# Query, key and index-query projections of the second block with tokens on the partitions, and attention's heads two steps apart

**Trace summary.** How to read it: one execution, slowest core, us unless ns; L and a number is a source line. 1 busy time by engine, 2 the same in 40 slices (tenths; PEclk the granted TensorE clock), 3 DMA queues, 4 the chain that set the end, 5 groups by cost and what they waited for, 6 DMA issues and landing times.

```text
span 2708.8 us, 34833 instructions
## 1 busy us (share of the span) xinstructions
PE 2469.4 (91%) x13652; PEld 2047.3 (76%) x13652; DVE 1776.8 (66%) x2678; ACT 1297.4 (48%) x2040; POOL 981.6 (36%) x638
## 2 busy tenths in 40 slices
PE   6999899998998899999878989999998878999998
PEld 5777778876787678787667668898786766677997
DVE  4677679845876699635666565786437664666783
ACT  5455454454464544343345354565432444554663
POOL 1342446422422466333223443233233232532332
PEclk9999999998999999999888899999998988999999
DMA  5344469852354499644323235455542332244554
GB/s 179 98 121 147 163 234 331 288 152 90 109 165 153 125 333 334 217 129 125 93 86 94 80 107 156 140 158 177 160 141 85 105 91 86 77 135 150 167 158 138
DMA packets 270883, 411.77 MB, mean 152 GB/s; under 512 B 12736, under 2 KB 156224, under 8 KB 270400
## 3 DMA queue, kind: packets, MB, share of 16 engines
q1 hardware_dynamic: 256192, 356.07, 42.7%
q0 software_dynamic: 14528, 53.48, 5.5%
HBM read 408.45 MB, written 1.05 MB: 151 GB/s over the span
## 4 chain that ended last, share of the span: by engine, by line
PE 49%; DVE 29%; ACT 12%; issue 7%; POOL 2%; DMA 1%; DVEq 0%; SPq 0%; ACTq 0%; POOLq 0%
PE bank L629 49%; DVE arena L1726 6%; ACT w_hi L1185 5%; DVE w_lo L1701 5%; DVE tmp L1726 4%; DVE prob L1726 3%; DVE tmp L1718 2%; DVE probT L1726 2%; DVE arena L1718 2%; ACT prob L1188 1%; POOL arena L2415 1%; ACT L1187 1%; ACT arena L1187 1%; ACT arena_r L1187 1%; POOL w_lo L2400 1%
## 5 line engine op out<-in xcount | busy, mean ns | idle before, releaser
L629 PE MATMUL bank<-w_hi,arena_r 128*128 128x512 f32 (+1 forms) x3264 | 1046.4, 397 | 40.4 <-DVE w_lo L1701 12.0
L1185 ACT ACTIVATE w_hi<-raw 128x1024 fp32r<-128x1024 f32 (+1 forms) x672 | 692.2, 1050 | 609.6 <-PE bank L629 588.0
L1701 DVE TENSOR_TENSOR w_lo<-raw,w_hi 128x1024 fp32r<-128x1024 f32 (+1 forms) x432 | 617.5, 1442 | 555.4 <-ACT w_hi L1185 553.2
L2400 POOL TENSOR_TENSOR w_lo<-raw,w_hi 128x1024 fp32r<-128x1024 f32 (+2 forms) x240 | 592.0, 2467 | 825.1 <-ACT w_hi L1185 824.0
L629 PE MATMUL bank<-arena_r,w_hi 128*128 128x256 f32 x4288 | 807.4, 290 | 21.2 <-POOL w_lo L2400 10.3
L629 PEld LDWEIGHTS bank<-w_hi,arena_r 128*128 128x128 f32 x3264 | 622.5, 192 | 182.7 <-DVE w_lo L1701 20.9
L629 PEld LDWEIGHTS bank<-arena_r,w_hi 128*128 128x128 f32 x4288 | 685.4, 196 | 52.0 <-issue 27.0
L629 PE MATMUL bank<-w_lo,arena_r 128*128 128x512 f32 (+1 forms) x1632 | 639.4, 392 | 0.0
L629 PE MATMUL bank<-arena_r,w_lo 128*128 128x256 f32 x2144 | 614.8, 287 | 0.0
L629 PEld LDWEIGHTS bank<-arena_r,w_lo 128*128 128x128 f32 x2144 | 420.6, 196 | 0.0
L629 PEld LDWEIGHTS bank<-w_lo,arena_r 128*128 128x128 f32 x1632 | 314.1, 192 | 61.3
(11 more groups left out here) (184 smaller groups left out, 2455.7 us busy)
## 6 DMA issues: line engine op xcount, KB each, us to landing
raw<-in_w_in SPq DMA_DIRECT2D x284, 512.0 KB, 3.8
raw<-in_w_up SPq DMA_DIRECT2D x132, 512.0 KB, 4.6
arena<-in_w_ada POOLq DMA_DIRECT2D x96, 512.0 KB, 6.6
raw<-in_w_down SPq DMA_DIRECT2D x88, 512.0 KB, 4.7
raw<-in_w_gate SPq DMA_DIRECT2D x44, 512.0 KB, 5.5
raw<-in_w_out SPq DMA_DIRECT2D x32, 512.0 KB, 4.4
raw<-in_w_so SPq DMA_DIRECT2D x32, 512.0 KB, 4.3
raw<-in_w_ro SPq DMA_DIRECT2D x16, 512.0 KB, 4.0
```

Of the source, the lines that this page charges most:

```text
L629: return e.matmul(out, lhsT, rhs, start=start, stop=stop, skip_group_check=skip)
L1185: return e.activation(out, in_, func, scale=scale)
L1701: e.tensor_tensor(w_lo[u % SPLIT][:, 0:n * width], raw[u % RAW][:, 0:n * width], h.bitcast(F32), ALU.subtract).then_inc(*up("lo_by_vector" ...
L2400: e.tensor_tensor(w_lo[u % SPLIT][:, 0:n * width], raw[u % RAW][:, 0:n * width], h.bitcast(F32), ALU.subtract).then_inc(*up("lo_by_gpsimd" ...
```

**Old kernel.**

- time, median of 3: 2705.9 us (2704.77 to 2712.01)
- profiled execution: 2710.6 us, span 2708.8 us
- PE (TensorE matmul) busy: 2469.4 us, 91%
- VectorE (DVE) busy: 1776.8 us, 66%
- ScalarE (ACT) busy: 1297.4 us, 48%
- GpSimd (POOL) busy: 981.6 us, 36%
- mean granted TensorE clock: 0.954
- chain that ended last: PE 49%, DVE 29%, ACT 12%, issue 7%, POOL 2%, DMA 1%

**Reference program.**

```python
proj = h @ w_in[l]
q, k, v, iq, ik, iw, z, xbc, dt_raw, ga, gm = jnp.split(proj, SPLIT_POINTS, axis=-1)
q = apply_rope_2(rms_norm_2(q.reshape(bsz, seq, ATTN_HEADS, HEAD_DIM), q_norm_g[l]), cos, sin)
k = apply_rope_2(rms_norm_2(k.reshape(bsz, seq, ATTN_HEADS, HEAD_DIM), k_norm_g[l]), cos, sin)
iq = apply_rope_2(iq.reshape(bsz, seq, IDX_HEADS, IDX_DIM), cos, sin)
ik = apply_rope_2(ik[:, :, None, :], cos, sin)[:, :, 0, :]
...
logits = jnp.einsum("bqhd,bsd->bqhs", iqb, ik)
score = jnp.einsum("bqh,bqhs->bqs", iwb, jax.nn.relu(logits)).astype(jnp.float32) * IDX_SCALE
score = jnp.where(causal[None], score, -jnp.inf)
_, sel = lax.top_k(score, n_keep)        # 64 keys of each query
...
s = jnp.einsum("bqhd,bqkhd->bhqk", qb, kg).astype(jnp.float32) * scale
p = jax.nn.softmax(s, axis=-1).astype(v.dtype)
return jnp.einsum("bhqk,bqkhd->bqhd", p, vg)
```

**Change tried.** q, k and index queries are now made with tokens on the partitions (`TOKENS`, groups of 512 channels). The squares are taken by ScalarE and summed by a VectorE reduction; VectorE multiplies by cosine and sine tables that hold the norm's gains and are laid out by token (`head_tables`), GpSimd adds the two parts and scales them, and TensorE transposes the finished heads four tiles at a time back to channels on the partitions, from where ScalarE copies them. The index key is turned to tokens, rotated there and turned back. The order is new: index queries and key first, then q, k and v as filler beside selection, whose eight rounds are cut into pieces of two. The projections take turns over four PSUM banks there. In attention a head's probabilities are turned two steps after its scores, and its output follows one step later. Projections yield once per unit instead of once or twice per group, in every stage, and the rates of the weaves are set anew to fit.

```diff
         run(stage("norm", l, "mix2"))
-        run(stage("spread", l))
-        run(stage("linear", l, "q2"))
-        run(stage("linear", l, "k2"))
-        iq = stage("linear", l, "iq")
-        next(iq)
-        run(stage("head_rstd", l))
-        run(iq)
-        filler = chain(*[stage("linear", l, n) for n in ("v2", "z_b")])
+        run(stage("head_tables", l))
+        run(stage("linear", l, "iq"))
         run(stage("linear", l, "ik"))
-        next(filler)
+        filler = chain(*[stage("linear", l, n) for n in ("q2", "k2", "v2", "z_b")])
+        some(filler, 1)
         run(stage("index_key", l))
-        next(filler)
+        some(filler, 1)
         run(stage("index_query", l))
-        heads = stage("norm_heads", l)
-        weave(stage("select", l), (heads, 1.0), (filler, 1.0))
-        run(heads)
+        some(filler, 1)
+        run(stage("index_key_back", l))
+        some(filler, 1)
+        weave(stage("select", l), (filler, 2.1))
         run(filler)
         run(stage("linear", l, "dt"))
         filler, steps = chain(stage("linear", l, "xbc_a"), stage("linear", l, "xbc_b")), stage("time_steps", l)
-        weave(stage("attention", l), (filler, 0.4), (steps, 0.4))
+        weave(stage("attention", l), (filler, 0.8), (steps, 0.4))
         run(steps)
         run(filler)
...
-LINEARS2 = [("q2", "w_in2", C2_Q, 256, 4, D, 256), ("k2", "w_in2", C2_K, 256, 4, D, 256),
-            ("iq", "w_in2", C2_IQ, 256, 2, D, 256), ("ik", "w_in2", C2_IK, 256, 1, D, P),
+LINEARS2 = [("iq", "w_in2", C2_IQ, 512, 1, D, 512), ("ik", "w_in2", C2_IK, 256, 1, D, P),
+            ("q2", "w_in2", C2_Q, 512, 2, D, 512), ("k2", "w_in2", C2_K, 512, 2, D, 512),
             ("v2", "w_in2", C2_V, 512, 2, D, 512), ("z_b", "w_in2", C2_Z + 768, 256, 5, D, 256),
...
+HEADS_AT = {"q2": 0, "k2": 2, "v2": 4}
+
+
+def bank_set(name):
+
+    if name in ("w_ro", "w_pw", "w_out", "w_down", "w_out2", "w_down2") or name[:4] in ("gate", "val2") or (
+            name[:2] == "up"):
+        return 0, 1, 2, 3
+    return (0, 1, 2, 5) if name in ("iq", "ik", "q2", "k2", "v2", "z_b") else (0, 1, 2)
...
-            def sum_heads(l, n):
...
-            def head_rstd(l):
-                sum_heads(l, 7)
-                yield
+            def turn_heads(l, p):
+
+                for t in range(TT if p >= 0 else 0):
+                    n = 2 * p + t
+                    ready = [at("head scaled", l, n)]
+                    if p:
+                        ready.append(at("head copied", l, n - 2))
+                    else:
+                        ready.append(at("iq roped", l, t))
+                    turn(("heads turned", l, n), head_a[n % 4], banks[6 + t], 4, *ready)
 
             def index_key(l):
                 q.wait_ge(*at("ik raw", l))
-                q.wait_ge(*(at("group root", l - 1, SG - 1) if l else at("modulation", DEPTH - 1)))
-                for t in range(TT):
-                    done = e.transpose(banks[3][:, 0, t * IH:(t + 1) * IH], tmp[3][ID:ID + IH, 0, t * P:(t + 1) * P],
-                                       ident[ID:ID + IH, ID:ID + IH])
-                done.then_inc(*up("pe_index", "iw turned", l))
-                mm(banks[4][:, 0, :], cn("dup", ID), tmp[3][0:ID, 0, :], True, True)
-                mm(banks[4][:, 1, :], cn("rotdup", ID), tmp[3][0:ID, 0, :], True, True).then_inc(
-                    *up("pe_index", "ik turned", l))
+                if l == 0:
+                    q.wait_ge(*at("modulation", DEPTH - 1))
+                for t in range(TT):
+                    done = e.transpose(banks[3][:, 0, t * P:t * P + ID + IH], tmp[3][0:ID + IH, 0, t * P:(t + 1) * P],
+                                       ident[0:ID + IH, 0:ID + IH])
+                done.then_inc(*up("pe_index", "ik turned", l))
                 yield
 
             def index_query(l):
-                for j in range(2):
-                    q.wait_ge(*at("iq out", l, j))
-                    mm(banks[5 + j][:, :, :], cn("rot64"), iq[:, two(j), :], True, True).then_inc(
-                        *up("pe_index", "iq turned", l, j))
-                yield
-
-            def norm_heads(l):
...
             def select(l):
                 m = 0
...
                         if j % 2:
                             yield
-                    yield
+                    for _ in range(5):
+                        yield
 
             def attention(l):
                 nk = [P, S]
-                for i in range(AH + 2):
+                for i in range(AH + 3):
                     if i < AH:
                         h, bank = i, banks[3 + i % 2]
                         j, r0 = h // 2, 64 * (h % 2)
                         q.wait_ge(*(at("masked", l, h - 2) if h > 1 else at("index relu", l, 6 + h)))
                         q.wait_ge(*at("index relu", l, 7))
-                        q.wait_ge(*at("q2 roped", l, j // 2))
-                        q.wait_ge(*at("k2 roped", l, j // 2))
+                        for t in range(TT):
+                            q.wait_ge(*at("head copied", l, 2 * (j // 4) + t))
+                            q.wait_ge(*at("head copied", l, 4 + 2 * (j // 4) + t))
                         for t in range(TT):
                             n = nk[t]
                             done = mm(bank[:, t, 0:n], q2[r0:r0 + 64, j, t * P:(t + 1) * P], k2[r0:r0 + 64, j, 0:n],
                                       True, True)
                         done.then_inc(*up("pe_attention", "attention scores", l, h))
                         yield
-                    if 1 <= i <= AH:
-                        h = i - 1
-                        q.wait_ge(*(at("attention probT", l, h - 1) if h else at("head scaled", l, 7)))
+                    if 2 <= i < AH + 2:
+                        h = i - 2
+                        q.wait_ge(*(at("attention probT", l, h - 1) if h else at("bank read", last_in_5[l])))
                         q.wait_ge(*at("attention prob", l, h))
                         for kt in range(TT):
                             for t in range(TT):
...
                                     done = e.transpose(banks[5][:, kt, t * P:(t + 1) * P],
                                                        prob[h % 3][:, t, kt * P:(kt + 1) * P], ident)
                         done.then_inc(*up("pe_attention", "attention turned", l, h))
-                    if i >= 2:
-                        h = i - 2
+                    if i >= 3:
+                        h = i - 3
                         r0 = 64 * (h % 2)
                         if h % 2 == 0:
-                            q.wait_ge(*(at("attention o", l, h // 2 - 1) if h else at("head sines", l, 7)))
+                            q.wait_ge(*(at("attention o", l, h // 2 - 1) if h else at("head copied", l, 6)))
                         q.wait_ge(*at("v2 out", l, h // 8))
                         q.wait_ge(*at("attention probT", l, h))
...
+            def heads_squared(l, p):
+
+                name, i = (("q2", 0), ("q2", 1), ("k2", 0), ("k2", 1))[p]
+                for t in range(TT):
+                    n = 2 * p + t
+                    q.wait_ge(*(at("head sums", l, n - 2) if p else at("iq turned", l, t)))
+                    act(flat(tmp[1 + t]), result(q, l, name, i, t), ACT.Square).then_inc(
+                        *up("ac_heads", "head squares", l, n))
+
+            def heads_root(l, p):
+                for t in range(TT):
+                    n = 2 * p + t
+                    q.wait_ge(*at("head sums", l, n))
+                    act(head_ss[:, n, :], head_ss[:, n, :], ACT.Sqrt, scale=1.0 / HD, bias=eps_col).then_inc(
+                        *up("ac_heads", "head root", l, n))
+
+            def heads_copied(l, p):
+                dst = (q2, k2)[p // 2]
+                for t in range(TT):
+                    n = 2 * p + t
+                    q.wait_ge(*at("heads turned", l, n))
+                    act(dst[:, 4 * (p % 2):4 * (p % 2) + 4, toks(t)], four(banks[6 + t]), ACT.Copy).then_inc(
+                        *up("ac_heads", "head copied", l, n))
 
...
+                        elif name in HEADS_AT:
+                            p = HEADS_AT[name] + i
+                            if 1 <= p <= 4:
+                                heads_root(l, p - 1)
+                            if p >= 2:
+                                heads_copied(l, p - 2)
+                    if not whole:
                         yield
                         continue
+                    if name in ("q2", "k2"):
+                        heads_squared(l, HEADS_AT[name] + i)
...
-                for i in range(AH + 2):
+                for i in range(AH + 3):
+                    if i >= 3:
+                        h = i - 3
+                        q.wait_ge(*at("attention turned", l, h))
+                        if h > 1:
+                            q.wait_ge(*at("attention out", l, h - 2))
+                        pt = probT[h % 2]
+                        act(pt[:, 0, :], banks[5][:, 0, :], ACT.Copy)
```

(165 more changed lines are left out.)

318 lines of the change are left out of this document (135 added, 183 removed).

**Outcome.** Run time went down by 4.9%.

The changed kernel takes 2576.38 us (2568.61 to 2579.7, 4 runs) beside 2708.95 us for the kernel before in the same session; the ratio is 0.9507, 95% interval 0.9478 to 0.9535. That is 132.6 us less. The forecast was 2640 us and its range ended at 2602 us.

A forecast was written before the change was run, and what follows sets the result against it. TensorE was taken to set the pace, though not cleanly; 17 + 15 + 5 - 4 = 33 us a layer, 66 us in two, gave 2706 - 66 = 2640 us, range 2602 to 2676 us.

The forecast's parts named there:

- The small float32 products leave TensorE: Both layers: rotations, reciprocal-root spreads and sums of squares go, transposes come in; 16 to 26 us a layer saved, say 17.
- Gaps ahead of attention: Selection in pieces, with more weight units beside it, saves perhaps 5 of the 10.4 us TensorE idles before attention.
- new waits: Where index keys and queries are turned twice with one unit between, some 4 us a layer go back.
- The clock: Fewer gaps may lift TensorE's granted clock; 0 to 8 us a layer, nothing beyond that counted.
- Attention's heads two steps apart: In attention, two steps between heads hide the transposes' waits for GpSimd's probabilities and ScalarE's copies; 15 us a layer.
- The rival: VectorE's one queue delays TensorE: 64 us of new waits less 34 of removed work, 2736 us; slower given 0.04.

**Why the prediction was wrong: the direction was right, the size half.**

The measured gain was 132.6 us (2709.0 to 2576.4 us) and the forecast 66 us. The main cause is in the stretch ahead of attention (index, q, k, v, selection), which went from 182.1 to 136.3 us in one layer and from 184.6 to 139.7 us in the other, 91 of the 132.6 us. TensorE lost 35 us of busy time a layer there, most of it small float32 products, and with VectorE's and GpSimd's steps on the heads out of its way it no longer waits for them: it was busy for 169 of 182 us, partly at half clock, and is now busy for 133 of 136 at full clock. The second cause is the finer steps of the projections, some 36 us, which the prediction did not count at all.

- **The small float32 products leave TensorE (17 us a layer in the sum, net of new transposes): right mechanism, sized too low.** With products of the removed shapes put back as a load into the changed kernel, it took 2629.2 us for 2576.4, and the stretch grew by 28.6 and 28.3 us. Less the 5.9 us of the new transposes that is about 23 us a layer. The prediction had a range of 16 to 26 us and took nearly its lower end, because small matmuls' busy times hold latency that overlaps. In the load run that hardly showed: the three groups held 30.8 us by themselves, TensorE's busy time rose by 29.0 us, and the stretch by 29 us. (By its own terms, 13.5 and 10.9 us gone with at most 10.9 more for the sums of squares, less 8 for transposes, the range ran to 27.)
- **Taking such work off alone brought almost nothing.** In the kernel before, with the rotations and spreads cut to 16 columns, which takes 14 of their 24.4 us a layer off TensorE, the time fell by 8 us only (2702.7 us, ratio 0.9971), and the stretch by 1.6 and 2.1 us; TensorE's wait for VectorE's scaled heads rose from 7.4 to 15.6 us, and the granted clock of the last 60 us fell from 0.86 to 0.83. The prediction took the products' time as a gain by itself. In these two runs it was one only in the changed kernel, where VectorE's and GpSimd's steps no longer stand between TensorE's.
- **Gaps ahead of attention (5 us saved, 4 us given back to new waits, a layer): too small, and the new waits did not come.** Idle time of TensorE went from 13.2 to 2.6 us, so 10.6 us were saved and none given back. Selection in pieces accounts for some 6 us of the stretch: with the eight rounds in one piece it took 142.5 us for 136.3. Taking 12 units of q and k ahead of selection as well changed nothing beyond that (2586.8 beside 2586.6 us). That leaves the missing chain of steps on the heads as the reason for the rest, which is argued by elimination: no run put that chain back. The Trainium skill, "Perfetto Trace Analysis", section "Optimization Strategy", says that a kernel whose most-contended engine changes over time may gain from interleaving those regimes; in the changed kernel's selection TensorE is busy for 60 of 60 us beside 38.8 us of VectorE's, which agrees, though the kernel before interleaved the two as well.
- **The clock (0 to 8 us a layer, not counted): it counts.** Before, TensorE was busy for 15.7 us of the stretch at a granted clock of 0.50, which is 1.2 GHz, and 12.3 us of these came with or right after a wait of 5.0 us for the heads. A rotation took 2.0 us there, where the like product took about 1 us at full clock (2.4 GHz) in the load run, and three weight matmuls took 0.64 us for 0.36. So the low clock cost an estimated 7 to 8 us a layer. After the change the clock is 1.00 throughout, and no wait is longer than 1.1 us. The Trainium skill, "TensorE: Matmul & The Clock Gate", section "Part 1: The HAM clock gate", says that the default state is throttled and activity releases the throttle; the traces agree, as the kernel before with its products cut short waited for 15.6 us instead of 7.4 and got 0.83 for 0.86.
- **Attention's heads two steps apart (15 us a layer): wrong, it brings nothing.** With the heads one step apart again the kernel took 2568.9 us beside 2576.4, intervals overlapping. The prediction took the waits for GpSimd's probabilities and ScalarE's copies as what a second step hides. They fell from 25.7 to 15.9 us, and attention did gain 8.5 us a layer, but from the filler: with projections stepping once or twice per group again and the heads still two steps apart, attention took 129.7 us for 119.7 and those waits were 22.8 us.
- **The finer steps of every projection were left out of the sum.** With projections stepping once or twice per group again the kernel took 2612.7 us, so one unit at a time is worth 36 us in all: 8 to 10 us a layer in attention, 6.7 in `gm` (34.7 for 28.0), 1.6 in the scan's output projection and 2 to 3 in z. The prediction gave the halved steps with doubled rates no term. They are more than a change of notation: two units are 5 to 6 us of TensorE in one piece, and a head's or a group's next product waits behind it, with ScalarE and VectorE waiting in turn. In `gm` and its neighbours TensorE idled for 9.0 of 140 us before and 4.4 of 131 after.
- **The rival (VectorE's queue holds TensorE up, 64 us of new waits) did not come:** VectorE is busy for 94.9 us of the stretch in both kernels, which is a larger share of 136 us than of 182, but nearly nothing on TensorE waits for it (2.6 us).

For the 45.8 us of one layer's stretch the traces and the load run give: 28.6 of products removed, less 5.9 of transposes; 10.6 of idle time; and, as estimates, 7 to 8 of the clock and 3.2 of weight units that cost 2.72 us with tokens on the partitions where they cost 2.88 with channels. That is about 44 us. The 6 us that the pieces of selection give back lie within the idle time and the clock: without them TensorE idled for 6.8 us. From attention on the gain is 42 us in both layers, of which the run with coarse steps gives back some 35. So of the forecast of 33 us a layer, the 15 for attention were not there, the 18 for the rest came to about 45, and another 18 came from the finer steps. That the direction held is sound; that the two wrong terms, 15 counted for nothing and 18 not counted, nearly cancel is luck.

**What to carry to other kernels.**

Work taken off the busiest engine pays only where that engine's work sets the time: look at the chain of waits and the clock of that stretch first, and if the chain runs over several engines, the removal alone may give little, as here (2 of 14 us), until the chain is gone too. When a main stage is mixed with filler, the size of a filler step can become a wait for the main stage's next instruction; halving it, at the same amount in all, is worth trying before the main stage's own pipeline is made deeper. A deeper pipeline that shortens one stage should be judged at the end of the next, where the gain may be lost again.

**What was not expected of the hardware.**

- Small float32 products on TensorE cost their full time, and more than four times that of a reduced-format matmul of the same columns. With products put back as a load in the changed kernel, the 10 products of 128 x 512 a layer took 9.8 us (the group of that shape held 15.3 us for 5.5), about 1 us each, while a reduced-format matmul of 512 columns takes 0.23 us (a unit of 12 every 2.72 us in the scan's output projection). The Trainium skill, "FP8 and Floating Point Precision", section "TensorE Precision Notes", says that true FP32 makes four passes through the array; the ratio here, between four and five, agrees.
- Waiting and the clock can give back what less work saves. With 14 us of products cut a layer in the kernel before, the stretch ahead of attention was only 2 us shorter: TensorE's wait for VectorE rose by 8.2 us, and with the granted clock at 0.83 for 0.86 in its last 60 us some 4 us went to the same matmuls running slower.
